# Weights split further ahead of the first block's boundaries, and wider first groups behind them

**Profiler page.** One profiled execution on the slowest core, in us unless ns is written; L12 is line 12 of the kernel. 1 busy time (PEld: TensorE's weight loads), 2 busy tenths in 40 slices (PEclk: granted clock), 3 DMA queues, 4 the chain that ended last, 5 costly groups with the idle time before them and its releaser, 6 DMA issues.

```text
span 2233.4 us, 43325 instructions
## 1 busy us (share of the span) xinstructions
PE 2171.7 (97%) x17522; PEld 2089.4 (94%) x17522; DVE 1520.5 (68%) x2614; ACT 1196.8 (54%) x2053; POOL 305.4 (14%) x285
## 2 busy tenths in 40 slices
PE   7999999899999999999999999999999999999998
PEld 7889989899988999899998999989999999999998
DVE  5776676887377576769856665767665665887654
ACT  4555455665446554556655444456444544565443
POOL 1000112100111001120002220001220221222211
PEclk9999999999999999999999999999999999999999
DMA  7334435355543353355554555435555555445553
GB/s 242 106 124 129 135 117 166 122 181 176 175 152 106 124 158 124 125 199 162 188 188 144 190 188 184 137 123 166 185 186 184 187 185 185 151 133 161 188 183 131
DMA packets 97815, 356.61 MB, mean 160 GB/s; under 512 B 10848, under 2 KB 12000, under 8 KB 97488
## 3 DMA queue, kind: packets, MB, share of 16 engines
q1 hardware_dynamic: 95328, 342.47, 47.3%
q0 software_dynamic: 2000, 10.38, 1.7%
q10 hardware_dynamic: 288, 0.99, 0.1%
HBM read 352.68 MB, written 1.12 MB: 158 GB/s over the span
## 4 chain that ended last, share of the span: by engine, by line
PE 87%; DVE 9%; ACT 2%; issue 1%; DMA 0%; POOL 0%; SPq 0%; DVEq 0%; ACTq 0%; POOLq 0%
PE pd L1252 26%; PE pd L1258 26%; PE pd L1255 26%; DVE wlo L2087 2%; DVE xl L2097 1%; PE pt L1357 1%; PE pd L1373 1%; ACT whi L1663 1%; PE ps L1332 1%; DVE h L2133 1%; DVE u L2126 1%; PE ps L1566 1%; PE pd L1479 1%; PE pd L1387 1%; PE ps L1345 0%
## 5 line engine op out<-in xcount | busy, mean ns | idle before, releaser
L1252 PE MATMUL pd<-xh,whi 128*128 128x256 f32 (+2 forms) x3584 | 1055.7, 295 | 18.8 <-issue 10.2
L1255 PE MATMUL pd<-xl,whi 128*128 128x256 f32 (+2 forms) x3584 | 1026.7, 286 | 11.6 <-DVE xl L2097 11.2
L1258 PE MATMUL pd<-xh,wlo 128*128 128x256 f32 (+2 forms) x3584 | 1024.6, 286 | 0.6 <-DVE wlo L2087 0.6
L1663 ACT ACTIVATE whi<-raw 128x1024 fp32r<-128x1024 f32 x650 | 684.9, 1055 | 628.6 <-PE pd L1258 613.9
L2087 DVE TENSOR_TENSOR wlo<-raw,whi 128x1024 fp32r<-128x1024 f32 x650 | 807.7, 1244 | 300.4 <-ACT whi L1663 298.5
L1252 PEld LDWEIGHTS pd<-xh,whi 128*128 128x128 f32 x3584 | 683.4, 191 | 46.1 <-issue 33.4
L1255 PEld LDWEIGHTS pd<-xl,whi 128*128 128x128 f32 x3584 | 682.2, 190 | 19.6 <-DVE xl L2097 15.7
L1258 PEld LDWEIGHTS pd<-xh,wlo 128*128 128x128 f32 x3584 | 684.0, 191 | 2.0 <-DVE wlo L2087 1.8
L1258 PE MATMUL pd<-ah,wlo 128*128 128x256 f32 (+1 forms) x1056 | 298.8, 283 | 0.0
L1255 PE MATMUL pd<-al,whi 128*128 128x256 f32 (+1 forms) x1056 | 297.8, 282 | 0.0
L1252 PE MATMUL pd<-ah,whi 128*128 128x256 f32 (+1 forms) x1056 | 297.5, 282 | 0.0
(11 more groups left out here) (319 smaller groups left out, 2485.4 us busy)
## 6 DMA issues: line engine op xcount, KB each, us to landing
raw<-in_w SPq DMA_DIRECT2D x648, 512.0 KB, 3.5
TA<-scr POOLq DMA_DIRECT2D x2, 1392.0 KB, 10.4
C<-in_c POOLq DMA_DIRECT2D x1, 2432.0 KB, 11.0
TD<-scr POOLq DMA_DIRECT2D x2, 1056.0 KB, 8.1
TD<-scr POOLq DMA_DIRECT2D x2, 768.0 KB, 13.3
h<-in_h SPq DMA_DIRECT2D x4, 272.0 KB, 7.0
out<-u SPq DMA_DIRECT2D x8, 128.0 KB, 1.8
C<-in_c POOLq DMA_DIRECT2D x1, 800.0 KB, 5.4
```

Source lines behind the costliest of these rows:

```text
L1252: e.matmul(out, hi, xh, start=begin, stop=False)
L1255: e.matmul(out, hi, xl, start=False, stop=False)
L1258: last = e.matmul(out, lo, xh, start=False, stop=end)
L1663: e.activation(m.whi[c % NSPL][:, 0:n], m.raw[c % NRAW][:, 0:n], ACT.Copy).then_inc(*self.up("ac_hi", ("hi", c)))
```

**Timings so far.**

- time, median of 3: 2235.82 us (2231.8 to 2236.16)
- the profiled execution: 2235.22 us, span 2233.4 us, granted clock 0.99
- PE busy: 2171.7 us, 97%, 17522 matmuls
- DVE busy: 1520.5 us, 68%
- ACT busy: 1196.8 us, 54%
- DMA, mean: 160 GB/s
- chain that ended last: PE 87%, DVE 9%, ACT 2%, issue 1%

**Task.**

```python
def first_block(h):                        # T = 272
    for l in range(2):
        u = rms_norm(h, norm_mix_pre[l])
        parts = split(u @ w_in[l])         # a_q, a_k, a_v, b_*, c_*, d_*, gate_logits
        o_a, o_b, o_c, o_d = diff_attention(...), gla(...), mla(...), window_gqa(...)
        branches = stack([o_a, o_b, o_c, o_d])
        merged = sum(branches @ w_branch[l] * sigmoid(gate_logits))
        h = h + rms_norm(merged @ w_out[l], norm_mix_post[l])
        z = rms_norm(h, norm_ffn_pre[l])
        f = conv_ffn(z, w_up, conv_w, conv_b, w_down)   # depthwise conv of width 3, gelu(gate) * val
        h = h + rms_norm(f, norm_ffn_post[l])
    return h[16:]

def second_block(x):                       # T = 256
    for layer in range(2):
        x = x + 0.5 * swiglu_ffn(x, ffn1...)
        x = x + (retention_dilated_mixer if layer == 0 else stick_breaking_mixer)(x)
        x = x + 0.5 * swiglu_ffn(x, ffn2...)
    return rms_norm(x, final_norm)
```

**Modification.** Ahead of each of these four boundaries, 12 chunks (the last six of the old stage and the first six of the new one, in this order) are split evenly over the last eight chunks' time, into the usual three buffers and four more (`more0` to `more7`) that lie over `oh`/`ol` and a part of the memory below; ScalarE and VectorE so split 12 chunks where they split eight, and split none of the next four behind the boundary. The first group behind the boundary is six tiles where the second mixer and the second block's first stage begin, and four tiles in the two convolution stages; three of its tiles are lent the three banks of the scores (`px`). The sum for the next root stands 5.0 chunks behind the boundary (3.6 for a convolution stage) where it stood at 2.62. In the convolution stages three of the tiles on scaled activations follow side by side (as before), and each `z` step waits for its k in the plan. The last head (h = 3) of attention a is turned and weighed 0.6 chunks later in both mixers. Every feed-forward stage of the second block gets the three lent banks for three tiles of its first group. The load of `C2` moves from the second convolution stage into the stage after it. The sequence of blocks in DRAM follows the plan.

```diff
--- before.py
+++ after.py
@@ -24,6 +24,7 @@
 NRAW, NSPL, LEAD = 4, 3, 2
+NMORE, EARLY = 4, 8.0
@@ -140,6 +141,10 @@
+def shifted(by, *spans):
+    return [(ring, key, a + by, b + by) for ring, key, a, b in spans]
@@ -150,6 +155,7 @@
         self.out_tiles, self.last_early, self.roots = {}, [], []
+        self.boundaries = []
@@ -168,7 +174,8 @@
-    def dense(self, tiles, by_k=False):
+    def dense(self, tiles, by_k=False, lent=0):
@@ -178,8 +185,8 @@
                     self.block(t, k)
-        for t in tiles:
-            self.hold("pd", t.begin, t.end + 0.4, t.key)
+        for i, t in enumerate(tiles):
+            self.hold("px" if i < lent else "pd", t.begin, t.end + 0.4, t.key)
@@ -192,7 +199,7 @@
-        for h in self.holds[ring]:
+        for h in self.holds[ring] + (self.holds.get("px", []) if ring == "pd" else []):
@@ -209,6 +216,41 @@
+
+    def split_ahead(self):
+
+        self.split_at = [c - LEAD for c in range(len(self.chunks))]
+        more = {}
+        for c0, room in self.boundaries:
+            n = NMORE + int(EARLY)
+            for i in range(n):
+                c = c0 + LEAD + NMORE - n + i
+                self.split_at[c] = c0 - EARLY + EARLY * i / n
+                more[c] = c0, room
+        free = [(-1e9, i, None) for i in range(NSPL)]
+        self.split_buf, self.split_before, self.split_room, extra = [], [], {}, {}
+        for c, t in enumerate(self.split_at):
+            places = [f for f in free if f[0] <= t + 0.01]
+            if c in more:
+                c0, room = more[c]
+                places += [f for f in extra.get(c0, [(-1e9, NSPL + i, None) for i in range(NMORE)]) if f[0] <= t + 0.01]
+            _, i, old = min(places, key=lambda f: (f[0], f[1]))
+            if i < NSPL:
+                free = [f for f in free if f[1] != i] + [(c + 1, i, c)]
+            else:
+                held = extra.setdefault(c0, [(-1e9, NSPL + j, None) for j in range(NMORE)])
+                extra[c0] = [f for f in held if f[1] != i] + [(c + 1, i, c)]
+                if old is None:
+                    self.split_room[c] = room
+            self.split_buf.append(i)
+            self.split_before.append(old)
+
+    def split_free(self, c):
+
+        old = self.split_before[c]
+        return [("used", old) if old is not None else None] + [("used", self.final[r]) for r in self.split_room.get(c, ())]
@@ -220,11 +262,14 @@
                 free.append((end, i, key))
+        for _, _, _, key in self.holds.get("px", ()):
+            self.buf["pd", key], self.before["pd", key] = RINGS["pd"] + self.buf["px", key], self.before["px", key]
+        self.split_ahead()
         for c, blocks in enumerate(self.chunks):
-            late = c in self.late
+            late, t = c in self.late, self.split_at[c]
             self.step("sp", c, "load", c)
-            self.step("ac", c - LEAD + (0.45 if late else 0.15), "hi", c)
-            self.step("dv", c - LEAD + (0.66 if late else 0.7), "lo", c)
+            self.step("ac", t + (0.45 if late else 0.15), "hi", c)
+            self.step("dv", t + (0.66 if late else 0.7), "lo", c)
@@ -288,7 +333,7 @@
             self.squares(stage, k, at + 0.11, "h")
-        self.norm_root(stage + 1, t + 2.62)
+        self.norm_root(stage + 1, t + (3.6 if STAGES[stage + 1][0] == "conv_ffn" else 5.0))
@@ -356,9 +401,10 @@
         aq, ak, av = T("a_q"), T("a_k"), T("a_v")
-        self.await_root(self.dense(aq[:3], True))
-        self.dense(aq[3:])
-        self.dense(ak)
+        qk = aq + ak
+        n = 6 if l else 3
+        self.await_root(self.dense(qk[:n], True, 3 if l else 0))
+        self.dense(qk[n:])
@@ -436,12 +482,12 @@
             t = self.fit(t, *self.score_room("a", l, h), ("P", one, 0.4, 5.0), ("P", two, 0.4, 3.8),
-                         ("st", one, 0.4, 3.8), ("st", two, 0.4, 3.8), ("PT", key, 4.0, 6.0),
-                         ("pt", ("turn", key, 0), 3.9, 4.4), ("pt", ("turn", key, 1), 4.45, 4.95),
-                         ("pd", ("o",) + key, 5.4, 6.4))
+                         ("st", one, 0.4, 3.8), ("st", two, 0.4, 3.8), ("PT", key, 4.0, 6.6),
+                         *shifted(0.0 if h < 3 else 0.6, ("pt", ("turn", key, 0), 3.9, 4.4),
+                                  ("pt", ("turn", key, 1), 4.45, 4.95), ("pd", ("o",) + key, 5.4, 6.4)))
...
             self.step("dv", t + 2.7, "a_mix", l, h)
-            self.turn_weigh(key, t + 3.9)
+            self.turn_weigh(key, t + (3.9 if h < 3 else 4.5))
@@ -536,6 +582,7 @@
         self.evac_y(stage, wo)
+        self.boundaries.append((int(self.now()), [(stage, "o")]))
@@ -568,27 +615,24 @@
         pairs = [(up[j], up[NFF + j]) for j in range(NFF)]
-        first = [pairs[0][0], pairs[0][1], pairs[1][0]]
-        for t in up:
-            t.x = "x" if t in first else "z"
-        self.await_root(self.dense(first, True))
-        self.last_early.append(first[-1])
+        order = [t for p in pairs for t in p]
+        for i, t in enumerate(order):
+            t.x = "x" if i < 4 else "z"
+        self.await_root(self.dense(order[:4], True, 3))
         r0 = self.root_at
-        self.dense([pairs[1][1], pairs[2][0], pairs[2][1]], True)
-        for p in pairs[3:]:
-            self.dense(p)
+        self.last_early.append(order[3])
+        self.dense(order[4:7], True)
+        self.dense(order[7:])
...
         self.late.add(c0 + 2)
-        if l:
-            self.step("gp", c0, "load_c2")
...
             for i, t in enumerate((g, v)):
-                s0, key, early = s, (stage, j, i), t in first
+                s0, key, early = s, (stage, j, i), t.x == "x"
@@ -601,21 +645,22 @@
         for k in range(8):
-            self.step("dv", r0 + 0.05 + 0.1 * k, "z_norm", stage, k)
-            self.step("ac", r0 + 0.1 + 0.1 * k, "z_hi", stage, k)
-            self.step("dv", r0 + 0.17 + 0.1 * k, "z_lo", stage, k)
+            s = max(r0 + 0.05 + 0.15 * k, order[0].begin + 4*(k + 1) / 8)
+            self.step("dv", s, "z_norm", stage, k)
+            self.step("ac", s + 0.05, "z_hi", stage, k)
+            self.step("dv", s + 0.12, "z_lo", stage, k)
...
         self.evac_y(stage, down)
+        self.boundaries.append((int(self.now()), []))
...
         pairs = [(up[j], up[NFF + j]) for j in range(NFF)]
-        self.await_root(self.dense([pairs[0][0], pairs[0][1], pairs[1][0]], True))
-        self.dense([pairs[1][1]])
-        for p in pairs[2:]:
-            self.dense(p)
+        order, n = [t for p in pairs for t in p], 6 if stage == 4 else 3
+        self.await_root(self.dense(order[:n], True, 3))
+        self.dense(order[n:])
@@ -631,6 +676,8 @@
             self.step("dv", s + 0.8, "act_lo", stage, j)
+        if stage == 4:
+            self.step("gp", c0 + 8, "load_c2", c0 + LEAD + NMORE - 1)
@@ -795,7 +842,7 @@
-RINGS = {"pd": 4, "pt": 1, "ps": 1, "po": 1, "sq": 3, "acc": 2, "tv": 2, "tn": 4, "P": 3, "PD": 2, "PT": 2, "st": 6,
+RINGS = {"pd": 4, "px": 3, "pt": 1, "ps": 1, "po": 1, "sq": 3, "acc": 2, "tv": 2, "tn": 4, "P": 3, "PD": 2, "PT": 2, "st": 6,
@@ -971,6 +1018,7 @@
         self.C1 = sb("C1", [128, n1])
+        self.OH_AT = self.top
@@ -978,6 +1026,11 @@
+
+        room = [r2 - 21088 + 4096 * i for i in range(5)] + [self.OH_AT + 4096 * i for i in range(3)]
+        for i in range(2 * NMORE):
+            self.top = room[i]
+            (self.wlo if i % 2 else self.whi).append(sb(f"more{i}", [128, 1024], F32R))
@@ -1000,6 +1053,8 @@
         self.ring["ps"], self.ring["po"] = [wide], [wide[:, 2, :]]
+        self.ring["px"] = [wide[:, i, :] for i in range(3)]
+        self.ring["pd"] += self.ring["px"]
@@ -1245,7 +1300,7 @@
         out = self.buf("pd", tile.key)[:, tile.span]
-        hi, lo = (w[c % NSPL][:, j * 128:(j + 1) * 128] for w in (m.whi, m.wlo))
+        hi, lo = (w[self.p.split_buf[c]][:, j * 128:(j + 1) * 128] for w in (m.whi, m.wlo))
@@ -1658,9 +1713,10 @@
         e, m, n = self.e, self.m, 128 * len(self.p.chunks[c])
-        for s in self.ahead(("raw", c), ("used", c - NSPL) if c >= NSPL else None):
-            e.wait_ge(*s)
-        e.activation(m.whi[c % NSPL][:, 0:n], m.raw[c % NRAW][:, 0:n], ACT.Copy).then_inc(*self.up("ac_hi", ("hi", c)))
+        i = self.p.split_buf[c]
+        for s in self.ahead(("raw", c), *self.p.split_free(c)):
+            e.wait_ge(*s)
+        e.activation(m.whi[i][:, 0:n], m.raw[c % NRAW][:, 0:n], ACT.Copy).then_inc(*self.up("ac_hi", ("hi", c)))
@@ -2082,9 +2138,10 @@
         e, m, n = self.e, self.m, 128 * len(self.p.chunks[c])
-        for s in self.ahead(("hi", c), ("used", c - NSPL) if c >= NSPL else None):
-            e.wait_ge(*s)
-        e.tensor_tensor(m.wlo[c % NSPL][:, 0:n], m.raw[c % NRAW][:, 0:n], m.whi[c % NSPL][:, 0:n].bitcast(F32),
+        i = self.p.split_buf[c]
+        for s in self.ahead(("hi", c), *self.p.split_free(c)):
+            e.wait_ge(*s)
+        e.tensor_tensor(m.wlo[i][:, 0:n], m.raw[c % NRAW][:, 0:n], m.whi[i][:, 0:n].bitcast(F32),
@@ -2854,9 +2911,9 @@
-    def load_c2(self):
```

(5 more changed lines are left out.)

**Estimate beforehand.** TensorE was taken to bound the kernel, starving at the first block's boundaries. Boundary gains of 20.5 us plus about 3 us for the turn, less about 1.5 us given back, left 22 us less: 2214 us, between 2204 and 2226.

**After the run.** The edit hardly moved the run time (-0.34%).

| kernel | median of its runs, us | to the kernel before, 95% interval |
|---|---|---|
| before | 2235.82 (2231.80 to 2236.16) | |
| changed | 2226.29 (2225.79 to 2229.69) | 0.9966 (0.9952 to 0.9981) |

The change makes the kernel 0.34% faster, about 7.6 us by the ratio and 9.5 us by the medians, not the forecast 22 us. The profiled execution of the changed kernel is its slowest (2229.69 us, span 2227.9 us, against a span of 2233.4 us before), so the two traces differ by 5.5 us only.

A forecast was written before the change was run, and what follows sets the result against it.

The forecast's parts named there:

- the gain of 5 us at each convolution boundary: At the two convolution-stage boundaries: four tiles hold 11.9 us of matmuls, gaining about 5 us each.
- the boundaries with six tiles: At the other two boundaries: six tiles hold 17.8 us against VectorE's 12.6 us, starving ends, gaining about 6 and 4.5 us.
- The later root costs nothing: Where six tiles hold 17.8 us of matmuls, more than VectorE's 12.6 us, the later root was to cost nothing.
- Turning the fourth head of attention a 0.6 chunks later: In attention: the later turn takes away about 3 us of the 5.4 us that TensorE waits for P.
- The price of faster bursts and later banks: Faster bursts of loads and banks that come free later were to give back about 1.5 us of the gain.
- The part that stays: At each boundary, about 4 us of loss stays: 2.59 us idle and about 1.5 us around it, before the next stage's first matmul.

**Why the prediction had the direction and missed the size.**

Some words first. TensorE takes the activations as eight blocks of 128 features, the eight k, and the weights as chunks of eight blocks; each chunk is split ahead of its use into a rounded part `whi` (on ScalarE) and a rest `wlo` (on VectorE). At the start of a stage the first group of output tiles, three before the change and four or six with it, goes k by k on activations that are not scaled yet, while VectorE and ScalarE make each k. Then the root of the norm must come. In the convolution stages the tiles behind this group read activations scaled anew: `z_norm` on VectorE, `z_hi` on ScalarE, `z_lo` on VectorE, the "z steps".

**The main cause of the measured gain is the splitting of weights ahead of the boundaries.** Without it and with all the rest of the change the kernel took 2241.78 us, 0.35% more than the kernel before; with it, 2226.29 us, 0.34% less. With it and the groups of three tiles of before, the kernel took 2223.97 us. The wide groups alone bring nothing: without the splits ahead, and with the z steps in the old order, the kernel took 2236.56 us (ratio to before 0.9999 to 1.0018). The later turn of one attention head and the later load of `C2` are in all four of these kernels, so they do not make the difference. The prediction gave the splits no term of their own and treated them as a help to the wide groups. The reason is in what TensorE waited for: without the splits ahead, its tiles in the three banks lent by the attention scores wait 8.0 us for `whi` and `wlo`. TensorE can go on before the root only with weights, and these come from VectorE and ScalarE, which are at the eight k just then.

**The step that failed is the gain of 5 us at each convolution boundary.** It was argued from the first pass of eight k alone: four tiles hold more work than three. That part is right, since TensorE stood 6.2 us ahead of the kernel before after three chunks at the first of these boundaries. It lost 7.1 us in the next seven chunks, and the two boundaries ended at -0.9 and -1.0 us. More than half of this loss, 3.8 us, comes from one number of the change that the prediction didn't cost: the z steps of two k stand 0.15 chunks apart in the plan and not 0.1. So VectorE takes up the next k only after `z_lo` of this k, and `z_lo` waits for ScalarE each time. The eight `z_lo` came 1.67 us apart, and TensorE takes a k of three tiles in 9 matmuls of 0.123 us, 1.11 us, so it starved again, waited 1.8 us for a PSUM bank behind that, and then did 21 matmuls in 4 us at a granted clock of 0.60. With 0.1 chunks and all else as changed they came 1.05 us apart, the granted clock in the same 4 us was 1.00 with 34 matmuls, the two boundaries gained 2.9 and 3.1 us, and the kernel took 2219.76 us, 6.5 us less.

The other 3.3 us of that loss stay with 0.1 chunks too. TensorE is through its four tiles early and then waits 1.4 us for the first scaled activations behind the root, and 1.5 us for a bank that the convolution frees. (The profile puts the first of these waits down to `whi`. Its weights lie in the buffers split ahead, and it ends 0.1 us after the first `z_hi`.) So 2 us of each forecast 5 us would be missing even with the z steps right: with splits ahead, three tiles gain 2.2 and 2.6 us at these boundaries and four tiles 2.9 and 3.1 us. The fourth tile is worth some 0.6 us by these traces, less than what single traces differ by.

**At the boundaries with six tiles the mechanism was right at one and mis-sized at the other.** About 6 and 4.5 us were forecast; the traces show 4.9 and 1.5 us. Into the second mixer TensorE no longer waits within the group. Into the second block it gains 4.2 us in the group and gives 2.7 us back behind it. Six tiles wait for the root there, and their banks come free only one by one through a chain of ScalarE, GpSimd and VectorE. Rows of the changed kernel's timeline:

```profile
1214.31 0.42 DVE L2176 TENSOR_TENSOR tb<-ps,rs 128x256 f32<-128x256 f32 x1 [5.59 <-PE ps L1313]
...
1219.56 0.36 PE L1307 MATMUL pd<-xh,whi 128*128 128x256 f32 x1 [1.08 <-DVE tb L2660]
```

VectorE empties the first of the six at 1214.31 us, and at 1219.56 us TensorE has waited 1.1 us for the bank that `silu_up` (L2660) frees; a wait of 0.5 us for `wlo` follows, and the kernel before waits for nothing in 1215 to 1235 us. These two make 1.6 of the 2.7 us. Three tiles with the splits ahead gain 1.4 us at this boundary too, so the wider group shows 0.1 us here and 2.2 us at the second mixer. With the last head's turn as before, which changes nothing here, this boundary gained 0.2 us and not 1.5 us, at a lower granted clock, so the 0.1 us is within what single traces differ by. I hold the chain of the evacuation for the reason; no run changed it.

**The later root costs nothing** where the group is six tiles, as was forecast. With the root at 3.1 chunks and the z steps at 0.1 the kernel took 2222.52 us against 2219.76 us with the later root, and the two boundaries with six tiles moved by less than 0.1 us. I had taken VectorE's idle 5.6 us before the root for a loss after seeing the result; that was wrong.

**Turning the fourth head of attention a 0.6 chunks later** was to give 3 us. With the turn as before the kernel took 2229.21 us, which would make it worth about 3 us, but the intervals overlap. In the second mixer the wait for P (2.2 us) was replaced by one for `wlo` (3.1 us), and the changed kernel is 1.0 us behind the kernel before there at the same granted clock, 0.97. What the turn is worth is open.

**The price of faster bursts and later banks**, 1.5 us together, came out on one side only. The bursts cost nothing: twelve chunks were split and loaded in the time of eight, at 270 GB/s, and TensorE's offset to the kernel before moved by less than 0.1 us over the last eight chunks ahead of each boundary. The banks did: TensorE's waits for banks that `tb` steps free rose from 1.9 us to 5.1 us over the span.

**The part that stays**, 4 us a boundary in the forecast, was right in its idle time, 2.6 us at each of the four starts of a stage, 10.4 us together, and too small as a whole. Counted in matmuls, the kernel before did 237 in 600 to 640 us and the changed kernel 275 of the 324 that fit; the 49 that are missing are about 6.0 us. Not all that is missing is waiting: of the kernel before's 10.7 us there, TensorE's waits are 5.3 us, and the granted clock of 0.95 and 0.88 in the two halves takes, by my estimate, 3.4 us (0.05 and 0.12 of 20 us); in the changed kernel, at 0.91 and 1.00, it takes 1.8 us. The prediction named no clock. The pace of the first pass, 11.6 to 12.6 us for eight k, has in part a cause of its own in the trace. When GpSimd adds squares, VectorE's operation beside it takes twice as long:

```profile
614.87 0.50 DVE L2154 SCALAR_TENSOR_TENSOR xl<-h,G,xh 128x272 fp32r<-128x272 f32 x1
...
615.91 0.91 POOL L2888 TENSOR_TENSOR acc<-acc,sq 128x272 f32<-128x272 f32 x1 [3.85 <-ACT sq L1760]
616.11 1.01 DVE L2154 SCALAR_TENSOR_TENSOR xl<-h,G,xh 128x272 fp32r<-128x272 f32 x1
```

The same operation takes 0.50 us alone and 1.01 us when it starts while GpSimd's 0.91 us are running. Six operations of this pass are stretched so, by about 2.9 us of its 11.6 us; no run took the adds away. The Trainium skill, SBUF — State Buffer, section "SBUF: two separate sides", says that VectorE with two inputs in SBUF and GpSimd share a pair of ports under an exclusive lock that is held for a whole instruction. By that rule the second `xl` waits for the end of the add and then runs. The trace agrees in that each of the six ends 0.3 us after the add beside it, and that an operation begun before the add takes its usual time; 0.3 us is less than the 0.50 us that the operation takes alone.

In short: of 22 us forecast, about 12 us were missing at the convolution boundaries (5 us forecast and about -1 us found at each), of which the z steps account for 8 us in the traces and 6.5 us in the medians, and 3 us at the last boundary. Splits ahead, wide groups and z steps at 0.1 together gave 2219.76 us, still 5.8 us over the forecast of 2214 us.

**What to carry to other kernels.**

Work that TensorE can do before a norm's root helps only if its weights are ready as well, so take the producers of weights out of the bottleneck stretch first and widen the group second; here the first was worth 9 us with narrow groups (at the four boundaries, by the traces) and 15.5 us with wide ones (2241.78 to 2226.29 us), and the second, at best, 4 us on top (2223.97 to 2219.76 us). When a wait is filled at one pass, follow the trace to the next pass and count whether the engines there deliver faster than TensorE eats: at the first convolution boundary a hole of 6 us closed and one of 7 us opened. In a kernel with fixed order on each engine, leave room for the next item's first step between the two steps of one item that go over another engine: 0.05 chunks in a plan cost 6.5 us.

**What the runs showed of the hardware.**

TensorE's granted clock differs between executions of the same work. In 90 to 100 us, in the first mixer, where small matmuls and dense blocks mix, the kernel before had this stretch:

```profile
90.00:100.00 10.00, 10.00 (x52) 7.44 (x52) 5.42 (x11) 5.26 (x16) 0.00 (x0) 0.83 0.16 54
```

and the changed kernel, whose program is the same up to here:

```profile
90.00:100.00 10.00, 10.00 (x63) 7.75 (x63) 6.34 (x16) 6.73 (x18) 0.00 (x0) 1.00 0.26 83
```

A granted clock of 0.83 means that part of the stretch ran at 1.2 GHz and the rest at 2.4 GHz. It is 52 matmuls against 63, and chunk 24 begins 1.4 us later. So 1.4 us of the first mixer's +2.6 us have nothing to do with the change. One more of the eight traces has 0.83 here, that without the splits ahead and with the z steps at 0.1, whose program is the changed kernel's up to this place; the other five have 1.00. A difference between two traces that comes in a step of about 1.5 us is therefore looked for in the granted clock first. The Trainium skill, TensorE: Matmul & The Clock Gate, section "What's actually happening", says that the throttled state is the default and that activity releases it. The trace agrees behind the boundaries: after 2.6 us without a matmul the changed kernel's first stretch there has a granted clock of 0.91, and the next, without a wait, 1.00. In 620 to 640 us the kernel before, which starved a second time, had 0.88.
